# Scatters of turned rows issued in the router's stage instead of the experts' stage

**Trace summary.** The page is one execution under the profiler, slowest core; times in us unless marked ns, Lnnn a source line. Parts: engine busy times, 40 slices in busy tenths (PEclk is TensorE's granted clock), DMA queues, the critical chain, the costliest instruction groups (busy, mean ns, idle before and its releaser), DMA issues. The chain is left out here.

```text
span 2094.4 us, 32083 instructions
## 1 busy us (share of the span) xinstructions
PE 1939.1 (93%) x11352; PEld 1622.5 (77%) x11352; DVE 1296.8 (62%) x1958; ACT 1045.0 (50%) x1689; POOL 95.9 (5%) x62
## 2 busy tenths in 40 slices
PE   4998899899999999997998999887999999999993
PEld 2996555599999998986986555876888888888883
DVE  3725656574323323356627565656888888888886
ACT  4214444454112111144235254546888888888884
POOL 0330000000000000001300000002000000000001
PEclk9999999899999999998999999898999999999997
DMA  6205502202223213213125601158967191826464
GB/s 253 95 26 200 201 34 93 106 11 81 66 81 96 81 61 91 72 40 104 57 81 214 267 1 41 62 196 335 410 253 302 69 354 50 337 105 265 175 245 160
DMA packets 130339, 302.25 MB, mean 144 GB/s; under 512 B 17984, under 2 KB 63936, under 8 KB 127296
## 3 DMA queue, kind: packets, MB, share of 16 engines
q1 hardware_dynamic: 124240, 279.10, 36.5%
q10 hardware_dynamic: 3120, 11.28, 1.4%
q0 software_dynamic: 2880, 10.49, 1.3%
HBM read 358.73 MB, written 28.61 MB: 185 GB/s over the span
## 5 line engine op out<-in xcount | busy, mean ns | idle before, releaser
L2267 DVE TENSOR_TENSOR ex_wl<-ex_raw,ex_wh 128x1024 fp32r<-128x1024 f32 x351 | 419.8, 1220 | 32.7 <-ACT ex_wh L2145 22.2
L2145 ACT ACTIVATE ex_wh<-ex_raw 128x1024 fp32r<-128x1024 f32 x351 | 368.1, 1060 | 79.5 <-PE psum L2202 48.1
L2546 PE MATMUL psum<-norm_out,ex_w_hi 128*128 128x320 f32 x1408 | 269.0, 309 | 3.8 <-PEq L1586 3.8
L2202 PE MATMUL psum<-ex_wh,ex_he_hi 128*128 128x512 f32 (+1 forms) x624 | 243.6, 390 | 11.1 <-DVE ex_wl L2267 11.1
L2202 PE MATMUL psum<-ex_wl,ex_he_hi 128*128 128x512 f32 (+1 forms) x624 | 233.7, 375 | 0.0
L2202 PE MATMUL psum<-ex_wh,ex_he_lo 128*128 128x512 f32 (+1 forms) x624 | 233.3, 374 | 0.0
L2546 PEld LDWEIGHTS psum<-norm_out,ex_w_hi 128*128 128x128 f32 x1408 | 223.3, 188 | 4.1 <-DVE ex_w_lo L2417 4.0
L2417 DVE TENSOR_TENSOR ex_w_lo<-side,ex_w_hi 128x1024 fp32r<-128x1024 f32 (+1 forms) x82 | 82.6, 1014 | 165.0 <-ACT ex_w_hi L2413 164.8
L2546 PE MATMUL psum<-norm_out,ex_w_lo 128*128 128x320 f32 x704 | 165.8, 308 | 0.0
L2202 PEld LDWEIGHTS psum<-ex_wh,ex_he_hi 128*128 128x128 f32 x624 | 118.3, 190 | 33.5 <-issue 9.2
L2202 PEld LDWEIGHTS psum<-ex_wh,ex_he_lo 128*128 128x128 f32 x624 | 118.6, 190 | 22.1 <-issue 2.9
(11 more groups left out here) (406 smaller groups left out, 3825.5 us busy)
## 6 DMA issues: line engine op xcount, KB each, us to landing
ex_raw<-moe_gate_up SPq DMA_DIRECT2D x221, 512.0 KB
ex_raw<-moe_w_down SPq DMA_DIRECT2D x143, 512.0 KB
x<-moe_gate_up SPq DMA_DIRECT2D x65, 512.0 KB
wmod_ssd<-w_mod SPq DMA_DIRECT2D x56, 512.0 KB, 6.3
wmod_at<-w_mod SPq DMA_DIRECT2D x24, 512.0 KB, 4.3
side<-ffn_w_gate SPq DMA_DIRECT2D x22, 512.0 KB, 3.8
side<-ffn_w_up SPq DMA_DIRECT2D x22, 512.0 KB, 3.8
mx_qkv_room<-w_in SPq DMA_DIRECT2D x10, 1024.0 KB, 5.0
```

Source lines behind the costliest of these rows:

```text
L2145: act.activation(wh[:, i % RING], raw_of(i), ACT.Copy).then_inc(*hi_done.up(1))
L2202: last = pe.matmul(p.psum[:, 2 + g % 2, 0:width], h[:, k], w[:, i % RING, cols], start=(k == 0 and m == 0), stop=(k == KD - 1 and m == 2))
L2267: dve.tensor_tensor(wl[:, i % RING], raw_of(i), wh[:, i % RING].bitcast(F32), ALU.subtract).then_inc(*lo_done.up(1))
L2546: last = pe.matmul(p.psum[:, home[i] + half, 0:HT], m[:, i % w.RING, cols], x[:, k, half * HT:(half + 1) * HT], start=(k == 0 and n == 0), ...
```

**Starting point.**

| what | us |
|---|---|
| time, median of 3 runs (lowest, highest) | 2095.58 (2094.49, 2097.42) |
| time of the profiled execution | 2096.19 |
| its span | 2094.4 |
| TensorE busy | 1939.1 (93%) |
| VectorE busy | 1296.8 (62%) |
| ScalarE busy | 1045.0 (50%) |
| GpSimd busy | 95.9 (5%) |
| TensorE waiting for VectorE's `ex_wl` at L2202, the whole experts' stage | 11.1 |

**Task.**

```python
def moe_swiglu(u, router, w_gate, w_up, w_down):
    logits = (u @ router).astype(jnp.float32)
    top_v, top_i = lax.top_k(logits, TOP_K)
    top_w = jax.nn.softmax(top_v, axis=-1)
    combine = jnp.sum(jax.nn.one_hot(top_i, N_EXPERTS, dtype=jnp.float32) * top_w[..., None], axis=-2)
    hidden = jax.nn.silu(jnp.einsum('bld,edf->blef', u, w_gate)) * jnp.einsum('bld,edf->blef', u, w_up)
    hidden = hidden * combine.astype(u.dtype)[..., None]
    return jnp.einsum('blef,efd->bld', hidden, w_down)
```

**Patch.** The ten scatters are issued by GpSimd at the end of its program in the router's stage, in the same order; they wait there for the cleared slots, for `slot` (a signal of its own) and for all five `ht` blocks. GpSimd has no program in the experts' stage any more. The waits of ScalarE, VectorE and SyncE for the scatters stay where they were.

```diff
+def scatter_rows(pool, r, j, b):
+
+    pool.indirect_dma_start(
+        out=r["slots"], out_offset=bass.IndirectOffsetOnAxis(ap=r["slot"][:, j, b:b + 1], axis=0),
+        in_=r["ht"][:, b], in_offset=None).then_inc(r["dispatched"], 16)
...
-    spread, rest_rows = p.sig("router_spread"), p.sig("router_rest_rows")
+    spread, rest_rows, slot_ready = p.sig("router_spread"), p.sig("router_rest_rows"), p.sig("router_slot")
...
                 pool.tensor_tensor(strict[:], p.tri[:, 0], p.ident[:], ALU.subtract).then_inc(*strict_ready.up())
+                pool.wait_ge(r["cleared"], 16 * (MAX_BLOCKS + 1))
+                pool.wait_ge(*slot_ready.at(1))
+                pool.wait_ge(*turned_act.at(TB))
+                for j in range(2):
+                    for b in range(TB):
+                        scatter_rows(pool, r, j, b)
...
-                link(dve, dve.tensor_copy(r["slot"][:], slot_f[:]))
+                dve.tensor_copy(r["slot"][:], slot_f[:]).then_inc(*slot_ready.up())
...
-            @block.gpsimd
-            def _(pool):
-                pool.wait_ge(r["cleared"], 16 * (MAX_BLOCKS + 1))
-                for j in range(2):
-                    for b in range(TB):
-                        pool.indirect_dma_start(
-                            out=r["slots"], out_offset=bass.IndirectOffsetOnAxis(ap=r["slot"][:, j, b:b + 1], axis=0),
-                            in_=r["ht"][:, b], in_offset=None).then_inc(r["dispatched"], 16)
```

**Forecast.** The prediction took TensorE to bound this stretch and summed 4.9 + 2.0 - 3.0 - 0.6 = 3.3 us won, forecasting 2092.3 us, 8 times in 10 between 2089.0 and 2096.5.

**Effect.** New time over old: 1.0024, so close to no change.

The changed kernel takes 2101.46 us (median of ten runs, 2099.79 to 2102.31); the kernel before took 2096.55 us beside it. The ratio is 1.0024, 95% interval 1.0016 to 1.0033: the change costs 4.9 us.

What follows compares the result with a forecast made beforehand.

Steps and rivals of the forecast that it cites:

- What is bound where: From the router's end into the first block: TensorE bounds the kernel, so gains or losses reach the end almost whole.
- What the change removes: First block, before the eighth weight piece: TensorE's 4.89 us wait goes, with the slow restart after it, 2.0 us.
- The slow restart after it: TensorE after the eighth piece's wait: 1.6 us saved on six matmuls, about 0.4 us on the matmuls after them.
- 0.6 us for that: Start of the experts' stage: a longer TensorE pause may cost another half us, entered in the sum as 0.6.
- When GpSimd is done: Router's stage end: ten scatter issues from about 1411.6 us take 12.4 to 13 us, ending at 1424.0 to 1424.6.
- The step that failed: Router's stage end: GpSimd is done some 3 us after TensorE; the experts' stage begins that much later, costing 3.0 us.
- The other side: Router's stage end waits for the scatters' landing, to about 1434 us: 12 us lost against 7 won, 2101 us; slower 0.09.

**Why the prediction was wrong.**

The forecast was a gain of 3.3 us, to 2092.3 us; measured was a loss of 4.9 us, to 2101.46 us, outside the range of 2089.0 to 2096.5 us.

**Main cause.** The end of the router's stage drains GpSimd's DMA queue, that is, it waits until this queue is done, and the wait lasts until the last scatter has landed. After the change the last scatter was issued at 1421.38 us, landed at 1430.28, and the experts' stage began at 1431.04 us, 11.56 us later than before when both are counted from the cast of the slots. With the drain taken out of the end of that one stage the same scatters at the same times gave 2089.15 us, 0.9968 of before (0.9955 to 0.998), where the change with the drain gave 1.0024. In the kernel before, taking the same drain out made no measurable difference (0.9999, 0.9989 to 1.0008). And the drain follows the landing, not the issuing or a fixed price: with twelve early weight pieces instead of twenty and the drain kept (2097.37 us), the last scatter was issued at the same time but landed 3.0 us sooner, and the stage began 2.95 us sooner, 0.77 us after the landing instead of 0.76.

**What is bound where: right.** TensorE bounds this stretch, and a shift of the first block's start goes to the end almost whole: the second block began 5.40 us later, the kernel took 4.9 us longer.

**What the change removes: right.** The 4.89 us wait before the first block's eighth weight piece is gone, as forecast. The slow restart after it, put at 2.0 us, is gone too, while the slow start at the stage's first piece, at a granted clock of 0.50, grew from 3.4 to 5.2 us after the longer pause (17.8 us instead of 6.19), which costs an estimated 0.9 us, half of the growth. The forecast had 0.6 us for that, from no row, and for a pause only some 3 us longer. The two together saved 1.27 us, against 1.4 forecast; that they came so close is in part luck, as the pause was much longer than the forecast's.

**When GpSimd is done: right.** Ten issues were to take 12.4 to 13 us; they took 12.5, from 1409.85 to 1422.33 us, 3.15 us after TensorE's last matmul, against 3 us forecast.

**The step that failed** is "GpSimd is done ..., some 3 us after TensorE, and the experts' stage begins that much later". It took an engine to be done with its last issue, and put the wait for the landing at nothing. In the kernel before, the scatters were issued in a stage that went on for 600 us after them, so its trace had no stage end with a scatter in flight, and the wait had never shown. The slip was 11.56 us instead of 3. Nor did any run show a stage end that waits for the issuing alone: without the drain the stage began 0.39 us after TensorE's last one-hot matmul, at 1420.99 us, while GpSimd issued until 1422.41.

**The other side** was named with this very mechanism: a stage end that waits for the landing behind the weight loads, 12 us paid against 7 won, 2101 us. Measured were 11.56 paid and 6.16 won. The mechanism and its sizes were right, and the chance given to the slower side, 0.09, was too low: the rows of the kernel before did not tell the two ends apart, so an even chance would have been fairer.

**Why the landing took so long.** With the drain kept, ten scatters of 512 KB landed in 8.4 us each in the median with twenty early weight pieces and in 5.3 us with twelve. With twenty, 2.52 MB of weights moved between the first scatter's issue and 1421 us; with twelve, none. With twenty, the scatters' queue (q0) had its first packet after 1414.0 us, over 4 us after the first issue at 1409.85; with twelve it came between 1411.5 and 1412.0, about 2 us after the issue at 1409.9. From then on it moved beside the weights' queue, q1 (packets, MB, share of 16 engines; changed kernel, 1414 to 1416 us):

```profile
q1 hardware_dynamic: 121, 0.43, 53.4%
q0 software_dynamic: 96, 0.39, 48.0%
```

The Trainium skill, DMA: Bandwidth & Descriptors, section "Queues, rings and completion order", says that each DMA engine takes turns between the queues it has work for, a packet at a time. Between 1414 and 1416 us the trace agrees: near-equal shares, 53.4% and 48.0%. What held the first packet 2 us longer is not shown. When the weights were through, over half of the scatters' bytes were still to move: 2.75 of 5.24 MB came after 1422 us, which at the 418 GB/s of that time is an estimated 6.6 us.

**What to carry to other kernels.**

A DMA moved from one stage to the stage before it is moved across that stage's end: ask what the end waits for, the issue or the landing. If the trace of the kernel before has no stage that ends with such a DMA in flight, it cannot tell, and both answers belong in the forecast with real chances. Here the early issue was a gain only with an end that does not drain the queue (0.9968 of the time before); fewer early weight pieces brought it no further than even (1.0006, 0.9996 to 1.0015); the consumers' own waits on the scatters' semaphore stayed in place and were enough.

**What the runs showed of the hardware.**

The drain of GpSimd's queue released the stage 0.76 and 0.77 us after the last scatter's landing, at landing times of 8.9 and 5.9 us, and with no scatter in flight it cost nothing that could be measured (0.9999, 0.9989 to 1.0008). Whether it would wait for other queues' transfers too is not shown: in the runs that kept it, the weights were through before the last scatter landed. GpSimd's issues took 0.95 us each in the router's stage (1.18 us the first), like the gathers of the combine (0.94 us), but up to 1.97 us beside VectorE's splitting of weights in the experts' stage; that VectorE's work is the reason was not tested. TensorE's 80 one-hot matmuls took 10.75 us at a mean granted clock of 0.85 in the changed kernel; in the run without the drain they took 12.11 us, from 1408.49 to 1420.60 us, at a lower mean, 0.75 over that stretch; why it was lower there stays open.
